# A decoder layer with a top-4-of-32 expert stage: output projection by channel chunks, gather in four parts between the first expert's matmuls, biases last, function tables loaded ahead

## What was changed

The input rows go to another buffer (`x_raw`) and are also transposed by TensorE at the start (`raw_xT`). The output projection is computed as eight chunks of 128 channels by all 256 tokens, with the weights stationary; each chunk is added to `raw_xT`, giving channels by tokens, which the router reads unnormalised. The gain of the norm is folded into the router's weights, and the norm's factor is applied to the logits. The sum of squares comes from ScalarE's squares, VectorE's adds and a matmul with ones. The rows are transposed back for the gather, and scaled there by ScalarE. The gather's second to fourth parts run between the first expert's chunks; the bias matmuls of gate_up go from the head of an expert to its last chunk; the rounding of the bias table and the gate table come later. Square-root tables are loaded by a dummy operation ahead of their use. The branch for further levels is taken before the last add to the residual, not behind it. The loads of four places are issued as each half of the output projection ends. The diff, cut to its core:

```diff
...
+        xn = sb("xn", [P, TB, D])
         xs = sb("xs", [P, TB, D])
-        xn = sb("xn", [P, TB, D])
+        raw_xT = xn[:, :, :].rearrange("p b n -> p (b n)").rearrange("p (c t) -> p c t", t=T)
         hT = sb("hT", [P, KC, T])
-        hT_parts = hT_high, _ = rounded("hT_high", "xn", 0, [P, KC, T]), rounded("hT_low", "hT", 0, [P, KC, T])
+        hT_parts = hT_high, _ = rounded("hT_high", "xs", 0, [P, KC, T]), rounded("hT_low", "hT", 0, [P, KC, T])
...
+        x_raw = early[:, 0:2048].rearrange("p (b n) -> p b n", b=TB)
+        squared = early[:, 1024:1536].rearrange("p (k t) -> p k t", k=2)
+        square_sum = early[:, 1536:1536 + T]
...
-                sp.dma_start(xs[:, b, :], x[0, P * b:P * b + P, :]).then_inc(x_in[b], 16)
+                sp.dma_start(x_raw[:, b, :], x[0, P * b:P * b + P, :]).then_inc(x_in[b], 16)
...
             sp.wait_ge(merged_ready, 2 * KC)
             for s in (4, 5):
                 slot_load(0, s, 0)
-            for s in (2, 3):
-                sp.wait_ge(group_used, NS - NG + s + 1)
-                slot_load(0, s, 0)
-            sp.wait_ge(router_done, 1)
-            for s in (0, 1):
-                slot_load(1, s, 1)
+            for half in range(2):
+                sp.wait_ge(out_done, 4 * half + 4)
+                slot_load(0, 2 + half, 0)
+                slot_load(1, half, 1)
...
             a.wait_ge(eps_set, 1)
+            a.activation(flag[:], eps[:], ACT.Sqrt)
             for b in range(TB):
                 a.wait_ge(x_in[b], 16)
-                square_root_of(xs, b, b)
+                square_root_of(x_raw, b, b, attn[:, 0:D], b + 1)
...
+            for b in range(TB):
+                for half in range(2):
+                    a.wait_ge(raw_done, 2 * b + half + 1)
+                    a.activation(raw_xT[:, 4 * half:4 * half + 4, P * b:P * b + P],
+                                 ps[:, 4 + 2 * b + half, :].rearrange("p (c t) -> p c t", c=4), ACT.Copy
+                                 ).then_inc(raw_copied, 1)
...
-            a.wait_ge(biases_in, 48)
-            for part in range(3):
+            a.dma_start(bdown[:], b_down[0]).then_inc(bdown_in, 16)
...
+            def round_bias(part):
                 rows = slice(0, NE * (3 - part))
                 if part:
                     a.wait_ge(bias_rest, part)
                 a.activation(bias_table[rows], bias_raw[rows], ACT.Copy).then_inc(bias_rounded, 1)
-            for b in range(TB):
-                a.wait_ge(x2_ready, 3 + b)
-                square_root_of(xs, b, 4 + b)
-            a.wait_ge(bias_rounded, 3)
-            a.dma_start(bdown, b_down[0]).then_inc(bdown_in, 16)
-            a.dma_start(gfin, g_final.partition_broadcast(P)).then_inc(gain_in, 16)
+            def square_of(j):
+                a.wait_ge(x2_ready, j + 1)
+                if j >= 3:
+                    a.wait_ge(sums_added, j - 2)
+                a.activation(squared[:, j % 2, :] if j else square_sum, hT[:, j, :], ACT.Square).then_inc(square_done, 1)
+            def copy_rows(half):
+                a.wait_ge(rows_done, half + 1)
+                for b in range(TB):
+                    a.activation(xs[:, b, 512 * half:512 * half + 512], ps[:, 2 + 2 * half + b, :], ACT.Copy
+                                 ).then_inc(rows_copied, 1)
+            def scale_rows(half):
+                for b in range(TB):
+                    cols = slice(512 * half, 512 * half + 512)
+                    a.activation(xn[:, b, cols], xs[:, b, cols], ACT.Copy, scale=stats[:, 2, 4 + b:5 + b]
+                                 ).then_inc(rows_scaled, 1)
+            for j in range(5):
+                square_of(j)
+            copy_rows(0)
+            square_of(5)
+            a.activation(flag[:], eps[:], ACT.Sqrt)
+            square_of(6)
+            square_of(7)
+            a.wait_ge(sums_done, 1)
+            a.activation(stats[:, 1, 4:6], ps[:, 7, NE:NE + TB], ACT.Sqrt, scale=1.0 / D, bias=eps[:, 0:1]
+                         ).then_inc(roots, 1)
+            a.wait_ge(rows_copied, 2)
+            a.wait_ge(recips, 5)
+            scale_rows(0)
+            copy_rows(1)
+            a.wait_ge(rows_copied, 4)
+            scale_rows(1)
             a.wait_ge(route_step, 5)
             for b in range(TB):
                 a.activation(e4[:, b, :], m8[:, b, 0:4], ACT.Exp, bias=nm[:, b:b + 1], accum_out=s4[:, b:b + 1]
                              ).then_inc(route_exp, 1)
-            def item(level, e):
+            a.wait_ge(biases_in, 48)
+            for part in range(3):
+                round_bias(part)
+            a.wait_ge(bias_rounded, 3)
...
+            def output_of(n):
+                a.wait_ge(ring_used, BLOCKS * n + BLOCKS)
+                a.activation(oE, ps[:, 5, :], ACT.Copy).then_inc(out_copied, 1)
+            def item(level, e, first=False):
                 n = NE * level + e
+                if not first:
+                    output_of(n - 1)
...
-                a.wait_ge(ring_used, BLOCKS * n + BLOCKS)
-                a.activation(oE, ps[:, 5, :], ACT.Copy).then_inc(out_copied, 1)
...
-            for b in range(TB):
-                a.wait_ge(final_step, 1)
-                square_root_of(xs, b, 6 + b)
+                a.wait_ge(ring_used, BLOCKS * NE * LEVELS)
+            a.activation(flag[:], eps[:], ACT.Sqrt)
+            output_of(NE - 1)
+            for b in range(TB):
+                a.wait_ge(last_added, b + 1)
+                square_root_of(xs, b, 6 + b, early[:, D:2 * D], 5 + b)
...
-            rest_of_bias(0)
-            for task in range(4):
-                half, b = task // 2, task % 2
-                v.wait_ge(out_done, task + 1)
-                cols = slice(512 * half, 512 * half + 512)
-                v.tensor_tensor(xs[:, b, cols], ps[:, 2 * b + half, :], xs[:, b, cols], ALU.add).then_inc(x2_ready, 1)
-                if task == 1:
-                    rest_of_bias(1)
-                if task == 2:
-                    normalise(xs, 0, 4, xn).then_inc(xn_ready, 1)
-                    for t in range(8, 10):
-                        to_hT(hT, 2, t, t - 4)
-            for t in range(10, 12):
-                to_hT(hT, 2, t, t - 4)
-            normalise(xs, 1, 5, xn).then_inc(xn_ready, 1)
+            def residual_of(j):
+                v.wait_ge(out_done, j + 1)
+                v.tensor_tensor(hT[:, j, :], ps[:, j % 2, 0:T], raw_xT[:, j, :], ALU.add).then_inc(x2_ready, 1)
+            def add_square(j):
+                v.wait_ge(square_done, j + 1)
+                if j >= 2:
+                    v.wait_ge(sums_added, j - 1)
+                v.tensor_tensor(square_sum, square_sum, squared[:, j % 2, :], ALU.add).then_inc(sums_added, 1)
+            for j in range(KC):
+                residual_of(j)
+                if j >= 2:
+                    add_square(j - 1)
+            v.wait_ge(roots, 5)
+            v.reciprocal(stats[:, 2, 4:6], stats[:, 1, 4:6]).then_inc(recips, 1)
+            v.wait_ge(recips, 5)
...
-            v.reduce_max(cntf, ps[:, 1, TB * NE:(TB + 1) * NE], AX).then_inc(route_step, 1)
-            v.wait_ge(route_step, 9)
-            v.tensor_scalar(posm[:, :, 0:NE], posm[:, :, 0:NE], 1.0, None, ALU.subtract).then_inc(route_step, 1)
-            v.tensor_copy(cnti[:], cntf).then_inc(tables_ready, 1)
-            v.wait_ge(route_step, 10)
-            v.wait_ge(tables_ready, 1)
-            most = v.value_load(cnti[0:1, 0:1], min_val=0, max_val=T)
+            v.wait_ge(route_step, 8)
...
+                    if quarter == 0 and isinstance(level, int):
+                        gate_table()
+                        v.wait_ge(tables_ready, 1)
+                        most = v.value_load(cnti[0:1, 0:1], min_val=0, max_val=T)
+                    if quarter in (1, 2) and isinstance(level, int):
+                        rest_of_bias(quarter - 1)
...
+                return most
+            def last_of_level(level, signal=added):
                 for b, bank in enumerate((6, 0)):
-                    add_to_residual(NE * level + NE - 1, b, bank)
+                    add_to_residual(NE * level + NE - 1, b, bank, signal)
...
-            experts(0)
+            v.reduce_max(cntf, ps[:, 1, TB * NE:(TB + 1) * NE], AX).then_inc(route_step, 1)
+            v.wait_ge(route_step, 9)
+            v.tensor_copy(cnti[:], cntf).then_inc(tables_ready, 1)
+            v.wait_ge(rows_copied, 4)
...
-            v.memset(flag[:], 0.0).then_inc(final_step, 1)
-            for b in range(TB):
-                v.wait_ge(roots, 7 + b)
+            last_of_level(0, last_added)
+            for b in range(TB):
+                v.wait_ge(roots, 6 + b)
...
+            t.wait_ge(masks_ready, 1)
+            for b in range(TB):
+                t.wait_ge(x_in[b], 16)
+                for half in range(2):
+                    for c in range(4):
+                        first = 512 * half + P * c
```

(165 more changed lines are left out.)

63 lines of the change are left out of this document (29 added, 34 removed).

## What the kernel has to compute

```python
h = rms_norm(x, g_mix)                     # x: 256 tokens x 1024 channels, float32
parts = split(h @ w_in)                    # queries, keys, values, gate logits
merged = (g_nsa * (nsa(...) @ w_branch_nsa) + g_fox * (fox(...) @ w_branch_fox)
          + g_mem * (memory(...) @ w_branch_mem))
x = x + merged @ w_out                     # the output projection, 1024 x 1024
h = rms_norm(x, g_ffn)
logits = h @ w_router + b_router           # 32 experts
top_val, top_idx = top_k(logits, 4); gate = softmax(top_val)
for e in range(32):                        # tokens of e gathered into its slots
    gu = h[tokens_of_e] @ w_gate_up[e] + b_gate_up[e]     # 1024 x 2048
    g = minimum(gu[:, 0::2], 7.0); u = clip(gu[:, 1::2], -7.0, 7.0)
    y[tokens_of_e] += gate * (((u + 1) * g * sigmoid(1.702 * g)) @ w_down[e] + b_down[e])
return rms_norm(x + y, g_final)
```

## Baseline

| what | before |
|---|---|
| median of 3 runs | 1310.24 us (1310.12 to 1313.62) |
| the profiled execution's own time | 1314.05 us |
| its span in the profile | 1312.2 us |
| TensorE busy | 1212.8 us (92%) |
| VectorE busy | 412.1 us (31%) |
| ScalarE busy | 280.1 us (21%) |
| mean granted TensorE clock | 0.986 of full speed |
| moved by DMA | 450.74 MB, mean 343 GB/s |

### One profiled run, no edit

One profiled execution on the slowest core, in us unless ns is written; L12 is line 12 of the kernel. 1 busy time (PEld: TensorE's weight loads), 2 busy tenths in 40 slices (PEclk: granted clock), 3 DMA queues, 4 the chain that ended last, 5 costly groups with the idle time before them and its releaser, 6 DMA issues.

```text
span 1312.2 us, 15132 instructions
## 1 busy us (share of the span) xinstructions
PE 1212.8 (92%) x6075; PEld 615.4 (47%) x6075; DVE 412.1 (31%) x814; ACT 280.1 (21%) x495; POOL 5.6 (0%) x25
## 2 busy tenths in 40 slices
PE   6999999999799999999999999899999989999985
PEld 5889877877653333333333333333333333333332
DVE  7742555547332222223212123211212122122212
ACT  6543455523301111111111111111111111111111
POOL 1000000000000000000000000000000000000000
PEclk9999899999799999999999999999999999999998
DMA  9646331324769999999999999999999999999993
GB/s 328 232 97 211 111 128 66 114 80 180 245 261 401 428 428 430 429 430 428 429 430 427 431 427 430 428 430 429 429 429 430 430 428 429 430 429 429 430 428 136
DMA packets 55962, 450.74 MB, mean 343 GB/s; under 512 B 11068, under 2 KB 12372, under 8 KB 31220
## 3 DMA queue, kind: packets, MB, share of 16 engines
q1 hardware_dynamic: 55556, 448.27, 82.9%
q10 hardware_dynamic: 336, 1.44, 0.4%
HBM read 448.64 MB, written 1.05 MB: 343 GB/s over the span
## 4 chain that ended last, share of the span: by engine, by line
PE 70%; DMA 17%; DVE 9%; ACT 3%; issue 2%; DVEq 0%; ACTq 0%; SPq 0%
PE ps L1633 27%; PE ps L1669 14%; DMA ring<-in_w_gate_up 10%; DMA extra<-in_w_gate_up 5%; PE ps L1256 4%; PE ps L1258 4%; PE ps L1257 4%; PE ps L1602 4%; PE ps L1349 3%; PE ps L1659 2%; DVE early L1175 1%; DVE early L1178 1%; DVE early L1169 1%; DVE early L1171 1%; ACT early L746 1%
## 5 line engine op out<-in xcount | busy, mean ns | idle before, releaser
L1148 DVE TENSOR_TENSOR xs<-ps,xs 128x1024 f32<-128x1024 f32 x66 | 80.7, 1225 | 579.1 <-PE ps L1602 568.8
L1669 PE MATMUL ps<-ring,early 128*64 128x512 f32 x768 | 170.1, 595 | 16.5 <-ACT early L746 16.5
L1633 PE MATMUL ps<-ring,mT 128*64 128x512 f32 x768 | 175.2, 596 | 6.2 <-DMA ring<-in_w_gate_up 6.0
L1633 PE MATMUL ps<-ring,hT 128*64 128x512 f32 x768 | 174.4, 596 | 1.7 <-DMA ring<-in_w_gate_up 1.6
L741 ACT ACTIVATE early<-early 128x512 f32<-128x512 f32 x32 | 20.2, 630 | 516.0 <-DVE early L1169 516.0
L1633 PEld LDWEIGHTS ps<-ring,mT 128*64 128x64 f32 x768 | 54.4, 136 | 117.1 <-issue 115.4
L1669 PEld LDWEIGHTS ps<-ring,early 128*64 128x64 f32 x768 | 53.0, 137 | 117.0 <-issue 95.9
L1633 PEld LDWEIGHTS ps<-ring,hT 128*64 128x64 f32 x768 | 53.5, 136 | 112.1 <-issue 110.1
L1256 PE MATMUL ps<-hT_high,ring_high 128*128 128x256 f32 x288 | 87.0, 302 | 1.2 <-PE ps L1258 0.9
L1257 PE MATMUL ps<-hT_low,ring_high 128*128 128x256 f32 x288 | 82.7, 287 | 0.0
L1258 PE MATMUL ps<-hT_high,ring_low 128*128 128x256 f32 x288 | 82.6, 287 | 0.0
(11 more groups left out here) (277 smaller groups left out, 1294.2 us busy)
## 6 DMA issues: line engine op xcount, KB each, us to landing
ring<-in_w_gate_up SPq DMA_DIRECT2D x96, 2048.0 KB, 29.5
ring<-in_w_down SPq DMA_DIRECT2D x48, 2048.0 KB, 31.1
extra<-in_w_gate_up SPq DMA_DIRECT2D x32, 2048.0 KB, 27.2
extra<-in_w_down SPq DMA_DIRECT2D x16, 2048.0 KB, 31.1
ring<-in_w_in SPq DMA_DIRECT2D x11, 2048.0 KB, 8.7
ring<-in_w_mem_kv SPq DMA_DIRECT2D x2, 2048.0 KB, 10.5
ring<-in_w_out SPq DMA_DIRECT2D x2, 2048.0 KB, 8.0
ring<-in_w_in SPq DMA_DIRECT2D x4, 512.0 KB, 7.1
```

What stands on the lines that cost most here:

```text
L1148: v.tensor_tensor(xs[:, b, :], ps[:, bank:bank + 2, :].rearrange("p h n -> p (h n)"), xs[:, b, :], ALU.add).then_inc(added, 1)
L1633: i = mm(ps[half, k, :], x_of[:, c, :], places[pos][:, col:col + 512], start=False, stop=c == KC - 1)
L1669: i = mm(ps[half, 5, :], lhs, places[pos][:, 1024 * r + 512 * h:1024 * r + 512 * h + 512], start=s == 0 and r == 0, stop=s == 1 and r == 3)
```

## Forecast, written ahead of the run

The prediction took the weight stream to set the pace from the first expert on, so the moment its slots come free counts. From 1310.2 us it took 8, 4 (tail) and 1.5 (start): 1296.7, predicted as 1297 us, range 1291 to 1303.

## On the chip

The edit saved 0.67% of the run time.

The kernel after took 1304.6 us in the median of 7 executions (1301.51 to 1306.87), the kernel before 1312.88 us in 7 (1310.12 to 1315.84). The ratio is 0.9933, with a 95% interval of 0.9918 to 0.9948: a small gain that is clear of the noise, 8.8 us by the ratio and 8.3 us between the two medians. The forecast was 1297 us with a range of 1291 to 1303, so the direction held and the time lies outside, 1.6 us above its upper end.

The account below looks back on a forecast made before the run.

Parts of the forecast that it names:

- The logits 9 us earlier: Output projection to router: with 192 matmuls of 256 columns, logits read at about 353 us, 9 us sooner than 361.8 us.
- Routing keeps its length: Between reading the logits and the gather: routing takes as long as before, no gain or loss.
- The first gather part costs 1 us more: Ahead of the first expert's matmuls: the gather's first part still pays a copy before the first matmul, about 1 us.
- 8 were forecast: First expert: its weight slots come free about 8 us sooner.
- The stream carries it to the end: From the first expert on: the weight stream sets the pace, so the 8 us gained there last to the end.
- The rival, narrow chunks at twice their time and about 1320 us: Output projection: chunks waiting for residual adds run at twice 11.7 us per 96, logits 23.4 us later; slower, chance 0.03.
- The tail, about 4 us: Kernel end: 1.41 us before the final norm, a 1.28 us table load and overlapped square save about 4 us.
- The start, up to 1.5 us: Kernel start: early table loads take 2.6 us off ScalarE; added input transposes leave 1.5 us or less.
- 1310.2 - 8 - 4 - 1.5 = 1296.7 us: Whole kernel: 1310.2 us less 8 for first expert's slots, 4 for the tail and 1.5 for the start.

## Review

### Why the prediction was right in direction and 7.6 us off

**Main cause.** The kernel is faster in the main because the rounding of the gate_up bias table no longer stands ahead of the residual adds on VectorE, and because the first expert is ordered so that TensorE needs nothing early that waits behind the rounding. Before, VectorE waited 11.3 us for that table, TensorE paused 5.46 us for a residual add, and the granted clock was at 0.50 (1.2 GHz) in two of the windows behind it. With the table late, the first expert in its new order (gather in parts, gate table and down bias later), and the projection in four tasks of 512 columns, the start and the tail as they were, the kernel took 1307.6 us, a ratio of 0.9955 (0.994 to 0.9969), which is about 5.9 of the 8.8 us. The two halves need each other: with the table late and nothing else moved, the logits came 11.9 us earlier, but TensorE then waited 4.45 us in the first expert for a copy that the down bias needs and that ScalarE did behind the rounding, and the kernel took 1310.5 us, a ratio of 0.9982. The new order in the first expert without the late table was not run. The second cause is the tail: from the last down block to the end it is 10.7 us where it was 14.5 us, and 14.5 us again with the tail alone put back.

**The logits 9 us earlier: right in size, wrong in reason.** The forecast had the logits read at 353 us, and they are read at 352.34 us, where it was 361.80 us. It gave the credit to the projection in channel chunks. Its count of that was nearly right: the 256-column matmuls start 0.119 us apart, which is 22.9 us for 192 where 23.4 us were forecast, and there is a wait of about 2 us in the first chunks (the trace shows 1.75 us ahead of the first logits matmul). But the 512-column matmuls before started 0.233 us apart, 22.4 us for 96, so the chunks save no matmul time. With four tasks and the bias table out of the way the logits are read at 349.95 and 350.48 us in two traces, so the chunks cost about 2 us. The forecast never asked what TensorE's pause of 5.46 us before was made of: the trace puts it down to VectorE's add, and what VectorE did right before that add is the bias table's rounding.

**Routing keeps its length: wrong, in the kernel's favour.** From the logits to the first gather it took 8.24 us before and 5.37 us after. The stretch before holds 13 and not 8 matmuls that only keep TensorE busy, with a mean granted clock of 0.83 where it is 1.00 after, and VectorE's count of the tokens and its read of that count stand ahead of the gather's selection tables before and behind them after. This pays back the chunks' 2 us and a little more: with four tasks the stretch was 8.46 us.

**The first gather part costs 1 us more: too little.** From the first gather to the first down matmul it took 30.04 us before and 33.04 us after, 3.0 us more. The gather in four parts is not cheaper than the whole one: with all four parts ahead and the rest as after, the logits read at 352.44 us, the first down matmul started at 389.06 us, 1.7 us earlier than after. And the second down bias in the last chunk holds up VectorE's clamp of the gates, since the add of its product ends at 386.43 us while the last gate matmul ended at 383.26 us; one chunk earlier brought 1.1 us. The misses of these three steps cancel for the most part: 9.3 us at the first down matmul, where 8 were forecast.

**The stream carries it to the end: right.** From the first down matmul to the end of the last down block it was 897.6 us in the trace before and 897.8 us in that after, and from the end of the first down block to the end of the last it was 890.5 to 891.3 us in all ten traces. So a microsecond lost or won up to the end of the first down block is one of the kernel. The rival, narrow chunks at twice their time and about 1320 us, did not come.

**The tail, about 4 us: right.** It was 3.8 us in the traces: the 1.41 us behind the branch are gone, the first block's square runs beside the second block's add (about 1.1 us), and the load of 1.28 us stands ahead of its need. The Trainium skill, in ScalarE: Activation LUTs, section What ACT_TABLE_LOAD costs, puts about 1283 ns on the load and a drain of some 1380 ns beside it. The load agrees; no drain shows here, as in the trace before the root starts at 1305.88 us, 0.02 us behind the end of the load that began at 1304.58 us.

**The start, up to 1.5 us: wrong, 0.2 us.** The table load is off the path as said, VectorE scales the first rows at 6.26 us instead of 8.96, and the first projection starts at 12.67 instead of 14.45 us. But the weights behind had not landed: the chain after leads through a first-projection weight in flight for 15.55 us from 5.28 us on. At the output projection 0.2 us of the lead are left (320.27 against 320.47 us).

**The step that failed: the sum, from one trace to a time.** It read 1310.2 - 8 - 4 - 1.5 = 1296.7 us, and the kernel took 1304.6 us, 7.9 us more. The terms that the traces can test were nearly right together: they sum to 13.5 us, and the two spans differ by 13.0 us (9.2 us up to the last down block for the forecast 8 and 1.5, and 3.8 us for the 4), which leaves 0.5 of the 7.9 us to them. What the sum had wrong is where it started and what it left out. Its base, the median of three executions, stood 2.6 us under the median of seven (1312.88 us). The remaining 4.8 us are the difference between two traced executions and two medians: the one before was 1.2 us above its median, the one after 3.1 us below its own, and 0.5 us lie outside the spans. The sum took the gain from the trace of a longer execution, with the granted clock at 0.50 in two windows ahead of the experts, and had no term for a clock that falls in some executions of the kernel after. In a second trace of the kernel before, of 1312.5 us, the first down matmul started 2.4 us earlier.

The kernel after does not always run at the full clock. Of eleven executions, the four with a mean clock of 0.994 or more took 1300.6 to 1301.7 us, the seven below it 1302.9 to 1306.9 us. None of the long ones was traced. The nearest is a long execution with the tail alone put back, whose last down block ended 6.1 us later than in the trace after: 2.8 us were lost in the attention stage, where the granted clock was 0.83 from 120 to 160 us against 0.91, and 2.6 us in the first down block, which took 9.71 us for 7.09 with the clock at 0.74 and 0.58 from 390 to 400 us. Whether the long executions of the kernel after lose at these two places isn't shown. Filling the pause ahead of the first down block gave 1301.2 us, in an interval that holds the kernel after too, and did not settle it.

That the clock follows what TensorE did shortly before is stated by the Trainium skill, in TensorE: Matmul & The Clock Gate, Part 1, which says that "the default state is throttled, and activity releases the throttle". The traces agree in that a fall stands behind the pause of 5.46 us, at 345 us; but in the first expert a pause of 2 us stood ahead of a fall in three of five traces, and the same pause went without one in the other two. What sets the fall off in one execution and not in another stays open.

### What to carry to other kernels

When a stream of weights sets the end, what counts ahead of it is when its buffers first come free; find each pause of the engine that frees them, and read what the releasing engine did just before it in its own program order. Here that was a table first used almost 40 us later (339.67 to 377.3 us). Moving such work pays only if no copy that the feeding engine needs early stands behind it in its new place: the table moved alone brought 0.2%, moved with the down bias, the gate table and the gather placed anew around it 0.45%. A forecast of less than 1% needs the time of the profiled execution set against the median, and a term for a clock that falls in some executions, also in stages that the change leaves alone.

### What was not expected of the hardware

Identical executions on one core lay up to 5.4 us apart, in step with the mean granted clock (1300.64 us at 0.996, 1306.06 us at 0.990). In five traces with a pause of 2 us of TensorE in the first expert the down block behind it took 7.09, 7.09, 8.55, 8.60 and 9.71 us. In the five with a pause of 0.27 or 0.77 us at the same place (the kernel before twice, the late bias table alone, the earlier down bias, the filled pause) it took 7.09 us each time. In the ten traces, whose kernels share the attention stage but for its first microseconds, the last branch matmuls started anywhere from 303.34 to 308.72 us, while the stream of weights behind the first down block took the same time within 0.8 us.
